# Hybrid decoder step: wide bias matmuls, regrouped small matmuls, another placing of modulation slabs, and a reordered start of layer 1

## What was changed

The slabs of layer 0's modulation in attention go to steps 2 to 8 and 15 to 23, where they stood at 6 to 21. The 48 of layer 1 are spread over feature chunks 4 to 43, where they stood at 0 to 43. In layer 1 the first six key and value blocks and two query blocks come ahead of the first turned keys. The values of the small block take 24 matmuls, where they took 40. The spatial gate's bias takes one matmul of all 128 rows for a bank, where each block had one of 8 rows. In the last tile of the final norm two of four groups of chunks are scaled by VectorE alone.

```diff
@@ -62,6 +62,10 @@
 FIRST = [j + k for j in range(8) for k in (8, 0)]
 
 
+
+ADA_STEPS = list(range(2, 9)) + list(range(15, 24))
+
+
 def slab_list():
 
     out = [("ada", 0, j) for j in FIRST]
@@ -77,8 +81,8 @@
                 out += [("kv", l, 1)]
             if t == 2 * nq + 1:
                 out += [("u", l, 0)]
-            if l == 0 and 6 <= t < 22:
-                out += [("ada", 0, 10 + t)]
+            if l == 0 and t in ADA_STEPS:
+                out += [("ada", 0, 16 + ADA_STEPS.index(t))]
         out += [("u", l, 1), ("u", l, 2)]
         out += [("ada", 0, j) for j in (32, 33)] if l == 0 else []
         out += [("u", l, 3)]
@@ -105,7 +109,7 @@
 
 def ada_beside(fc):
 
-    return range((48 * fc) // NFF, (48 * (fc + 1)) // NFF)
+    return range((48 * (fc - 4)) // (NFF - 4), (48 * (fc - 3)) // (NFF - 4)) if fc >= 4 else range(0)
 
 
 SLABS = slab_list()
@@ -713,7 +717,7 @@
         gv_at = lambda t: divmod(t - 2, NG) if 0 <= t - 2 < 2 * NG else None
         kv_at = lambda t: t - 1 if 0 <= t - 1 < len(kvs) else None
         u_at = lambda t: [divmod(2 * (t - 2 * nq - 1) + k, 3) for k in range(2)] if t > 2 * nq else []
-        ada_at = lambda t: 10 + t if l == 0 and 6 <= t < 22 else None
+        ada_at = lambda t: 16 + ADA_STEPS.index(t) if l == 0 and t in ADA_STEPS else None
 
         def before(p, n):
 
@@ -872,18 +876,20 @@
             pe.wait_ge(*at(*busy[q]))
             if qs[n] == "small":
                 pe.wait_ge(*at("p_T", (l, p, n, 1)))
-                for i in range(2):
-                    for par in range(2):
-                        o = bank[q][64 * par:64 * par + 64, i * 16:i * 16 + 16].rearrange("p (j t) -> p j t", j=2)
-                        r = i * 32 + par * 16
-                        a = PTs[:, r:r + 16].rearrange("p (j t) -> p j t", j=2)
-                        x = PTx[:, r:r + 16].rearrange("p (j t) -> p j t", j=2)
-                        for k in range(4):
-                            pe.matmul(o[:, :, 4 + k:5 + k], cV[:, i * 4 + k, :], a[:, :, 4 + k:5 + k], start=True, stop=False)
-                            pe.matmul(o[:, :, 4 + k:5 + k], Vsm[p][0:8, i * 64:(i + 1) * 64], x[:, :, 4 + k:5 + k],
-                                      start=False, stop=True)
-                        pe.matmul(o[:, :, 0:4], V[p][:, 0, i * 64:(i + 1) * 64], a[:, :, 0:4], start=True, stop=False)
-                        ins = pe.matmul(o[:, :, 0:4], Vsm[p][0:8, i * 64:(i + 1) * 64], x[:, :, 0:4], start=False, stop=True)
+                halves = [(i, par) for i in range(2) for par in range(2)]
+                r = lambda i, par: slice(i * 32 + par * 16, i * 32 + par * 16 + 16)
+                o = lambda i, par: bank[q][64 * par:64 * par + 64, i * 16:i * 16 + 16]
+                by_time = lambda v: v.rearrange("p (j t) -> p j t", j=2)
+                for i, par in halves:
+                    pe.matmul(o(i, par), Vsm[p][0:8, i * 64:(i + 1) * 64], PTx[:, r(i, par)], start=(i == 0), stop=False)
+                for i, par in halves:
+                    pe.matmul(by_time(o(i, par))[:, :, 0:4], V[p][:, 0, i * 64:(i + 1) * 64],
+                              by_time(PTs[:, r(i, par)])[:, :, 0:4], start=False, stop=False)
+                for i, par in halves:
+                    for k in range(4):
+                        ins = pe.matmul(by_time(o(i, par))[:, :, 4 + k:5 + k], cV[:, i * 4 + k, :],
+                                        by_time(PTs[:, r(i, par)])[:, :, 4 + k:5 + k], start=False,
+                                        stop=(i == 1 and k == 3))
             else:
                 pe.wait_ge(*at("p_T", (l, p, n, 0)))
                 pe.wait_ge(*at("p_Td", (l, p, n, 1)))
@@ -922,14 +928,22 @@
             around[0], turn[0] = 6, 0
             pe_slab(SLAB["kv", l, 0])
             early = 2 if l else 0
-            for t in range(len(kvs) + 1):
-                if early and t == 6:
-                    pe_q(0, 0)
-                    pe_q(0, 1)
-                if t < len(kvs):
+            if early:
+
+                for t in range(6):
                     pe_kv(0, t)
-                if t >= 1:
-                    pe_ktr(0, t - 1)
+                for t in range(early):
+                    pe_q(0, t)
+                for t in range(len(kvs)):
+                    pe_ktr(0, t)
+                    if t in (1, 3, 5, 6):
+                        pe_kv(0, {1: 6, 3: 7, 5: 8, 6: 9}[t])
+            else:
+                for t in range(len(kvs) + 1):
+                    if t < len(kvs):
+                        pe_kv(0, t)
+                    if t >= 1:
+                        pe_ktr(0, t - 1)
             for t in range(steps):
                 if early <= t and inside(t):
                     pe_q(*pn(t))
@@ -1251,7 +1265,7 @@
                 dve.wait_ge(*at("keep_out", 0))
             dve.memset(Qz[:, :, :], 0.0).then_inc(*up("Qz_zero", l))
             for t in range(len(kvs)):
-                if kvs[t] == "small":
+                if t == len(kvs) - (4 if l else 1):
                     dve_small_h()
                 dve_k(0, t)
             for t in range(steps):
@@ -1379,22 +1393,30 @@
 
 
         def pe_spatial(h):
+
+            three = [nxt() for blocks in banks_s]
+            row = lambda i, j: tabb("bs", l * 128 + i, l * 128 + j)
             for x, blocks in enumerate(banks_s):
-                q = nxt()
+                q, nb = three[x], len(blocks)
                 at_bank["sg", h, x] = q
                 pe.wait_ge(*at(*busy[q]))
+                if nb:
+                    pe.matmul(bank[q][:, 0:nb * 128].rearrange("p (b n) -> p b n", b=nb), sel(h),
+                              row(0, 128).unsqueeze(1).to_broadcast([128, nb, 128]), start=True, stop=False)
+                if x == 2:
+                    pe.matmul(bank[q][:, 256:256 + nh], sel(h), row(128 - nh, 128), start=(nb == 0), stop=False)
+                    pe.matmul(bank[q][:, 264:264 + SG], sel(h), row(0, 1).to_broadcast([128, SG]), start=False,
+                              stop=False)
+            for x, blocks in enumerate(banks_s):
+                q = three[x]
                 for k, b in enumerate(blocks):
-                    o = bank[q][:, k * 128:(k + 1) * 128]
-                    pe.matmul(o, sel(h), tabb("bs", l * 128, l * 128 + 128)[0:8, :], start=True, stop=False)
-                    ins = pe.matmul(o, M["Gall"][:, h, b - gb0, :], M["wm"][:, h, :], start=False, stop=True)
+                    ins = pe.matmul(bank[q][:, k * 128:(k + 1) * 128], M["Gall"][:, h, b - gb0, :], M["wm"][:, h, :],
+                                    start=False, stop=(x < 2 and k == len(blocks) - 1))
                 if x == 2:
-                    o = bank[q][:, 256:256 + nh]
-                    pe.matmul(o, sel(h), tabb("bs", l * 128 + 128 - nh, l * 128 + 128)[0:8, :], start=True, stop=False)
-                    pe.matmul(o, M["Gall"][:, h, 0, :], M["wm"][:, h, 128 - nh:128], start=False, stop=True)
-                    o = bank[q][:, 264:264 + SG]
-                    pe.matmul(o, sel(h), tabb("bs", l * 128, l * 128 + 1)[0:8, :].to_broadcast([8, SG]), start=True,
+                    pe.matmul(bank[q][:, 256:256 + nh], M["Gall"][:, h, 0, :], M["wm"][:, h, 128 - nh:128], start=False,
                               stop=False)
-                    ins = pe.matmul(o, M["Gall"][0:SG, h, NG - 1, :], M["wsd"][:, h, :], start=False, stop=True)
+                    ins = pe.matmul(bank[q][:, 264:264 + SG], M["Gall"][0:SG, h, NG - 1, :], M["wsd"][:, h, :],
+                                    start=False, stop=True)
                 ins.then_inc(*up("sg_mm", (l, h, x)))
                 busy[q] = ("sg_gate", (l, h, x))
 
@@ -1428,7 +1450,7 @@
 
         def sel(h):
 
-            return ident[0:8, h:h + 1].to_broadcast([8, 128])
+            return ident[:, h:h + 1].to_broadcast([128, 128])
 
 
         def act_side():
@@ -1788,15 +1810,26 @@
                            lambda n, c4: norm_dve_step(nm_next, n, c4, ("up_mm", (l, NFF - 1, 2))))
 
 
+        AT_ONCE = (2, 3)
+
         def final_dve(n, c4):
             a, z = tiles[n]
             if c4 == 0:
                 dve.wait_ge(*at("nrm_rs", (nm_next, n)))
+            if n == 2 and c4 in AT_ONCE:
+                for ch in range(4 * c4, 4 * c4 + 4):
+                    v = xT[:, ch, xc(a):xc(z)]
+                    ins = dve.scalar_tensor_tensor(out=v, in0=v, scalar=tab("g", 64 + ch, 65 + ch), in1=rs[n][:, 0:z - a],
+                                                   op0=ALU.mult, op1=ALU.mult)
+                ins.then_inc(*up("fin_z", c4))
+                return
             v = xT[:, 4 * c4:4 * c4 + 4, xc(a):xc(z)]
             dve.tensor_tensor(out=v, in0=v, in1=rs[n][:, 0:z - a].unsqueeze(1).to_broadcast([128, 4, z - a]),
                               op=ALU.mult).then_inc(*up("fin_t", (n, c4)))
 
         def final_act(n, c4):
+            if n == 2 and c4 in AT_ONCE:
+                return
             a, z = tiles[n]
```

(2 more changed lines are left out.)

## The program it belongs to

```python
def block(x, c, ...):
    mod = jax.nn.silu(c) @ w_ada + b_ada                # (D, 6 D) weights for 5 conditioning rows a core
    sh1, sc1, gt1, sh2, sc2, gt2 = split(mod, 6)
    h = rms_norm(x, g1) * (1 + sc1) + sh1
    q, k, v, gu, gv = split(h @ w_in)
    attn = sink_attention(rope(q), rope(k), v, ...)     # window of 128 keys; 4 samples a core use a cache
    gvn = rms_norm(gelu(gv), gm_gain)
    gm = gelu(gu) * (einsum('hij,bcjhd->bcihd', tril(ws), gvn) + bs)    # spatial gate, chunks of 128, 8 heads
    x = x + gt1 * (concat([attn, gm]) @ w_out)
    h2 = rms_norm(x, g2) * (1 + sc2) + sh2
    f = (silu(conv3(h2 @ w_gate)) * (h2 @ w_up)) @ w_down
    return x + gt2 * f
# after two layers: y = rms_norm(x, g_final)
```

## The kernel as it stood

| what | value |
|---|---|
| time, median of 3 (lowest to highest) | 3357.95 us (3356.39 to 3358.47) |
| the profiled execution's own time, its span on the slowest core (core 2) | 3372.59 us, 3371.4 us |
| busy: TensorE, VectorE, ScalarE | 3102.1 us (92%), 1756.8 us (52%), 908.0 us (27%) |
| 150 to 500 us (attention, layer 0): TensorE busy, DMA share, GB/s | 318.93 of 350 us, 0.52, 92 |
| 740 to 880 us (channel sub-layer of layer 0, its start) | 101.82 of 140 us, 0.86, 147 |
| 880 to 1700 us (the same, further on) | 820.00 of 820 us, 0.68, 113 |
| 1875 to 1960 us (start of layer 1) | 56.43 of 85 us, 0.78, 149 |
| 3340 to 3372 us (end) | 6.13 of 32 us, 0.71, 176 |

### Profiler output for the unedited kernel

The page is one execution under the profiler, slowest core; times in us unless marked ns, Lnnn a source line. Parts: engine busy times, 40 slices in busy tenths (PEclk is TensorE's granted clock), DMA queues, the critical chain, the costliest instruction groups (busy, mean ns, idle before and its releaser), DMA issues.

```text
span 3371.4 us, 60000 instructions; the slowest of 8 cores (3337.0 to 3371.4 us)
## 1 busy us (share of the span) xinstructions
PE 3102.1 (92%) x22372; PEld 1902.4 (56%) x22372; DVE 1756.8 (52%) x4090; ACT 908.0 (27%) x1929; POOL 149.0 (4%) x285
## 2 busy tenths in 40 slices
PE   2398899996999999999999789899999999999997
PEld 1254445554566666666665444466666666666664
DVE  0656542462455555555543666624755555555546
ACT  2255551051111111111112556720511111111114
POOL 0000000000000000000000000000000000000000
PEclk8598997897999999999999899989999999999998
DMA  9926557548868667666766622063353333333334
GB/s 229 163 50 106 104 104 158 128 85 135 145 100 132 106 105 121 112 108 113 119 103 113 131 44 56 14 144 95 74 106 76 76 76 76 76 76 76 76 56 109
DMA packets 59881, 343.46 MB, mean 102 GB/s; under 512 B 5544, under 2 KB 20168, under 8 KB 23760
## 3 DMA queue, kind: packets, MB, share of 16 engines
q0 software_dynamic: 40208, 286.64, 49.3%
q1 hardware_dynamic: 19392, 52.99, 5.6%
HBM read 607.30 MB, written 21.01 MB: 186 GB/s over the span
## 4 chain that ended last, share of the span: by engine, by line
PE 84%; DMA 7%; ACT 3%; issue 2%; DVE 2%; another core or an unknown queue 0%; POOL 0%; DVEq 0%; ACTq 0%; SPq 0%; POOLq 0%
PE P L1633 19%; PE P L1645 19%; PE P L1596 16%; PE P L1352 7%; PE P L914 5%; DMA ring<-w_all 4%; PE P L652 4%; PE P L1617 3%; PE P L778 3%; PE P L746 2%; PE P L292 2%; DMA xT<-x 1%; DMA away<-w_all 1%; PE P L1389 1%; PE P L1388 1%
## 5 line engine op out<-in xcount | busy, mean ns | idle before, releaser
L1320 DVE SCALAR_TENSOR_TENSOR xT<-P,modT,xT 128x386 f32<-128x386 f32 (+5 forms) x1152 | 682.8, 595 | 566.6 <-PE P L1596 381.2
L1691 ACT ACTIVATE c<-P,table_s 128x386 f32<-128x386 f32 (+3 forms) x264 | 172.2, 654 | 1201.8 <-PE P L1633 1201.8
L1633 PE MATMUL P<-hT,ring 128*128 128x345 bf16 (+2 forms) x2448 | 404.5, 321 | 5.4 <-DMA ring<-w_all 5.4
L1645 PE MATMUL P<-hT,ring 128*128 128x343 bf16 (+2 forms) x2448 | 394.1, 315 | 0.0
L1596 PE MATMUL P<-gT,ring 128*128 128x386 bf16 (+2 forms) x1920 | 337.9, 318 | 0.9 <-DMA ring<-w_all 0.9
L1740 DVE TENSOR_TENSOR gT<-c,P 128x386 bf16<-128x386 f32 (+2 forms) x264 | 140.9, 534 | 370.8 <-PE P L1645 334.5
L1633 PEld LDWEIGHTS P<-hT,ring 128*128 128x128 bf16 x2448 | 241.1, 99 | 143.7 <-issue 12.4
L1645 PEld LDWEIGHTS P<-hT,ring 128*128 128x128 bf16 x2448 | 238.7, 97 | 133.6
L1633 PE MATMUL P<-hT,far 128*128 128x388 bf16 (+2 forms) x1776 | 302.7, 325 | 8.8 <-DMA far<-w_all 8.8
L1645 PE MATMUL P<-hT,far 128*128 128x386 bf16 (+2 forms) x1776 | 297.3, 321 | 0.0
L1596 PE MATMUL P<-gT,far 128*128 128x386 bf16 (+2 forms) x1536 | 267.3, 316 | 0.0
(11 more groups left out here) (201 smaller groups left out, 3359.7 us busy)
## 6 DMA issues: line engine op xcount, KB each, us to landing
ring<-w_all POOLq DMA_DIRECT2D x203, 1024.0 KB, 13.8
far<-w_all POOLq DMA_DIRECT2D x55, 1024.0 KB, 10.7
away<-w_all POOLq DMA_DIRECT2D x14, 1024.0 KB, 10.8
xT<-x SPq DMA_DIRECT2D x4, 2320.0 KB, 45.4
xT<-x SPq DMA_DIRECT2D x2, 4060.0 KB, 18.7
x_keep<-xT SPq DMA_DIRECT2D x2, 3088.0 KB, 31.2
y<-xT SPq DMA_DIRECT2D x8, 686.0 KB, 5.0
xT<-x_keep SPq DMA_DIRECT2D x1, 3605.0 KB, 11.4
```

The costliest lines, as they stand in the source:

```text
L1320: ins = dve.scalar_tensor_tensor(out=xT[:, m, xc(a):xc(a) + p], in0=bank[b][:, 0:p], scalar=modT[:, l, gate + m, 0:1], in1=xT[:, m, xc(a): ...
L1633: ins = pe.matmul(bank[b][:, 0:z - a + 2], v[:, k, :], hT[:, k, hc(a) - 2:hc(z)], start=(k == 0), stop=(k == NCH - 1))
L1645: ins = pe.matmul(bank[b][:, 0:z - a], v[:, 16 + k, :], hT[:, k, hc(a):hc(z)], start=(k == 0), stop=(k == NCH - 1))
L1691: act.activation(out=ring_c(fc, ti)[:, 0:p], in_=bank[b][:, 0:p], func=AF.Identity, bias=tab("cb", l * 44 + fc, l * 44 + fc + 1), scale=ta ...
```

## Timing with the edit

The changed kernel takes 3260.23 us (median of 4 timings, 3259.74 to 3261.49) beside 3357.84 us before. The profiled execution spans 3259.2 us on core 2, the slowest core, which is also the slowest of the trace of before. Some executions of every kernel are slower because the cores of a die show a lower granted clock; all times and traces here come from the others.

A forecast was written before the change was run, and what follows sets the result against it. TensorE, busy 92% of the span, was taken to bound the kernel by its waits and instruction count; 24 + 10 + 6 + 10 + 6 + 2 = 58 us off 3357.95 gave 3300 us, range 3278 to 3326.

The forecast's parts named there:

- The gate, sized at 10 us: Spatial gate: dropping 96 bias matmuls, at an estimated 0.1 us each, gives 10 us on TensorE's path.
- The small block's values, sized at 6 us: Small block's values: dropping 64 matmuls, at an estimated 0.1 us each, gives 6 us on TensorE's path.
- The slabs, sized at 24 and 6 us: Layer 0: 24 of 32.3 us slab wait goes at the channel sub-layer's start; attention's second queries load ahead, 6 of 6.4.
- The start of layer 1, sized at 10 us: Layer 1's start: ready key and query blocks fill TensorE's 12.3 us stand, and gate-input slabs load earlier; 10 us.
- The end of the final norm, sized at 2 us: Final norm: its end gives 2 us.
- The feared loss: Chunks 4 to 43: denser slabs come late, 1.6 us wait in each of 40, costing 64 us, for 3364; slower 0.03.

## Afterwards

### Why the prediction was right in direction and wrong in size

The forecast added up 58 us: 24 and 6 for slabs placed otherwise, 10 for the start of layer 1, 10 and 6 for matmuls taken out of the gate and the small values, 2 for the final norm. Measured were 98. The two terms for matmuls, 16 us together, were worth about 60; the others, 42 us together, some 20 to 25. So the errors went both ways, and the main one was in what a matmul costs.

**The main cause.** TensorE paid for each change between matmuls of 8 rows and matmuls of 128 rows (the partitions that a matmul sums over); this was worth about 60 of the 98 us, some 40 in the gate and some 20 in the small values. The old spatial gate put a bias matmul of 8 rows ahead of every block's matmul of 128 rows, and the matmuls of a head started some 0.21 us apart, 4.19 us a head. With the old count and the old order but 128 rows in the bias they start 0.056 us apart, 1.26 us a head, and the whole kernel takes 3251 us on a chip where the kernel before takes 3351: the whole gain of the change, without its wide bias matmuls. With wide bias matmuls of 8 rows in one group ahead of the blocks it is 1.26 us a head too, and 3256 us. With the old gate put back the kernel takes 3294 us there, 38 to 43 us more than with these two.

The weight loads (PEld) show where the time goes. First the old order, 8 and 128 rows in turn, at a granted clock of 1.00 (core 5 of the kernel before), then the same order with 128 rows throughout (core 1):

```profile
550.17 0.09 PEld L1388 LDWEIGHTS P<-tableb_s 8*128 8x128 bf16 x1
550.18 0.22 PE L1388 MATMUL P<-tableb_s 8*128 8x128 bf16 x1
```

```profile
545.72 0.10 PEld L1402 LDWEIGHTS P<-tableb_s 128*128 128x128 bf16 x1
545.77 0.22 PE L1402 MATMUL P<-tableb_s 128*128 128x128 bf16 x1
```

With 128 rows throughout a load starts 0.05 us ahead of its matmul, beside the matmul before; where the rows change, load and matmul start together (0.01 us apart), and the start comes 0.10 us later, about as long as a load takes.

The Trainium skill (TensorEngine Tiling (Array Packing), Key Properties) says that a change of tiling mode drains TensorE. The traces agree, if 8 rows and 128 rows count as two modes: where each matmul changes its rows, the next starts 0.10 us later at the same clock (0.16 us against 0.056 us).

**The gate, sized at 10 us, was worth about 40.** The forecast counted 96 matmuls taken away at 0.1 us each. That was the failed step: the number of matmuls is worth nothing here (168 bias matmuls at 128 rows cost as much as 72), and what all of them cost, the block matmuls too, was not looked at. The trace of before held the answer. Its modulation, 32 accumulating matmuls of 5 columns and 128 rows with their weight loads, took 0.95 us, 0.03 us each; the gate's matmuls of 128 columns stood 0.16 to 0.22 us apart, and small matmuls of 2 columns that also changed rows 0.12 us. The columns don't account for that, and no engine was waited for. The mean durations of 260 and 191 ns said little, since matmuls overlap; the distance between starts said all.

The Trainium skill (TensorE: Matmul & The Clock Gate, Back-to-back issue gap) gives about 56 ns as the isolated distance of matmuls of 128 columns at full clock, and about 81 ns for a stream in which each loads weights. The trace with the narrow bias of 128 rows shows 0.056 us in such a stream, so the lower figure holds there.

**A part of that is the clock.** Each line gives a stretch in which the gate's heads follow each other: its length in us, busy time and number of instructions of TensorE, its weight loads, VectorE, ScalarE and GpSimd, then the granted clock (as a share of full speed), DMA share and GB/s. Before the change (core 2):

```profile
567.00:592.00 25.00, 25.00 (x143) 12.53 (x141) 10.49 (x28) 0.05 (x1) 1.06 (x2) 0.52 0.48 85
```

With the old gate put back into the changed kernel, then the changed kernel itself (both core 2):

```profile
560.00:572.00 12.00, 12.00 (x63) 5.99 (x63) 5.44 (x15) 0.00 (x0) 0.00 (x0) 0.50 0.04 8
```

```profile
548.70:556.10 7.40, 7.40 (x100) 5.58 (x96) 6.53 (x22) 0.00 (x0) 0.89 (x2) 1.00 1.04 176
```

TensorE counts as busy all the time in all three, but while rows alternate its granted clock is 0.50 to 0.52, the 1.2 GHz level, and with equal rows 1.00, 2.4 GHz. Before it fell, at 1.00 (core 5, 550 to 553 us of the trace of before), the alternating matmuls stood 0.16 us apart, and after it 0.22 us, where equal rows give 0.056 us: two thirds of the surplus of 0.16 us is the change of rows itself, and one third the clock.

**The small block's values, sized at 6 us, were worth 19.** They had 40 matmuls that changed between 128 and 8 rows each time, and took 4.95 us a call (349.56 to 354.51); grouped by rows, 24 take about 0.65 us. Four calls make 17 us, and with the old order and count alone put back the kernel's ratio went from 0.971 to 0.977, 19 us. What the calls leave unexplained, the clock behind them can account for: in the 5 us after it (354.51 to 359.51) the granted clock was 0.50, the 1.2 GHz level, and 8 matmuls of 512 columns took as long as 16 do after the change at 1.00. First before the change, then after it (core 2):

```profile
354.51 3.60 PE L914 MATMUL P<-away,hT 128*128 128x512 bf16 x8
```

```profile
348.89 3.61 PE L920 MATMUL P<-ring,hT 128*128 128x512 bf16 x16 [0.21 <-ACT Pr L994]
```

The failed step is the same: a price for each matmul taken away, where the order of rows set the time.

**The slabs, sized at 24 and 6 us, were worth 15 together.** The change takes four modulation slabs out of the start of layer 0's channel sub-layer, and leaves a gap in those beside attention, from which the forecast expected the second queries sooner. That four slabs out of the start of layer 0's channel sub-layer shorten it was right: 32.3 us of waits became 19.6 on core 2, and the stage lost 17.7 us, or 19.4 with only the slabs exchanged (18.6 by the medians of the cores); the 24 us were too high because 19.6 us of waits stayed. That a gap at steps 9 to 14 of attention frees the second queries was right too, and attention gains 15.1 us (14.6 by the medians). But the slabs that went to the last steps now load beside those of the gate, which runs faster than before: the gate of layer 0 waits 13.2 us for slabs on core 2, where with the old places it waits for none. The forecast left this out. The stage from the first gate projection to the output projection, medians of the eight cores, shows how the two parts meet:

| layer 0, us | slabs at the old steps | slabs at the new steps |
|---|---|---|
| gate with 8 rows | 118.0 | 123.8 |
| gate with 128 rows | 88.0 | 104.4 |

(The first figure is the kernel before, so it holds a call of the old small values, worth 3.0 us here beside the new steps; on cores 2 and 3 it is 127.8.) With the slow gate the new steps cost 6 to 9 us; with the fast one they take 16.5 us. The change of steps in attention, by itself, gave nothing: 14.6 us gained, 16.5 given back.

**The start of layer 1, sized at 10 us, gave 8.1 in its own stage** by the medians of the cores (10.4 on core 2). The stand of 12.3 us, in which TensorE waited for VectorE's first rotated keys, is filled; 6.2 us of shorter waits for ScalarE's copies stand in its place. On the whole time only about 4 us were seen, from two timings.

**The end of the final norm, sized at 2 us, gave nothing.** By the timelines the last scaling ended 2.3 us sooner after the last matmul group began (78.8 us in place of 81.1, core 2), but from there to the end of the span went 11.0 us in place of 7.5. Why the last stores took longer was not tried.

**The feared loss did not come.** The forecast's way to a slower kernel was a late slab in each of 40 feature chunks, 64 us. Chunks 4 to 43 carry 1.2 modulation slabs, and TensorE is busy 925.1 of 925.1 us from 820 to 1745 us: no wait for them.

**The sum.** Put back one at a time, the four parts cost 39, 19, 15 and about 4 us, 77 of the 98 measured; each of these ratios is uncertain by some 6 us. The traces say more, from one execution of each kernel. By the medians of the cores the gate costs 38.8 us in its two stages, the small values 24.0 in four, the slabs 16.7 (14.6 + 18.6 - 16.5) and the start 8.1: 87.6 us. The parts need not add up, as the last table shows: in the gate of layer 0 the fast gate is worth 19.4 us beside the new slab steps, and 27 to 30 beside the old ones. There the three parts put back singly come to 5.9 us (19.4 + 3.0 - 16.5), and together they are worth 13.6; these 7.7 us more make about 95. In layer 1's gate, where no modulation slab loads, they do add up: 19.4 and 6.8 us singly, 26.2 together.

### What to carry to other kernels

Where matmuls of few rows stand between matmuls of 128, read the distance between starts in the timeline, not the mean duration; if it exceeds what the columns need, group them by rows, or pad the small ones to 128 rows with zeros, which cost nothing in time here (1.26 us a head either way). Count the changes of rows, not the matmuls. And when a stage is made faster, look at what loads during it: slabs that a slow stage hid became its next limit here (13.2 us of waits).

### What the runs showed of the hardware

A change between 8 and 128 rows at every matmul brought the distance between starts from 0.056 us to 0.16 us at a granted clock of 1.00. The granted clock then fell to about 0.5, and the distance rose to 0.22 us, although the engine counted as busy throughout. Matmuls of 4 and of 8 rows in turn stood 0.04 us apart: that change cost no 0.10 us. Three forms of the gate with two changes a head (72 wide bias matmuls of 128 rows, 72 of 8 rows in a group, 168 narrow ones of 128 rows) all took 1.26 us a head.
